# Own slots for the sample's keys and values, and a later place for three norms

## The diff under test

The sample tile's keys and values get slots of their own (`kOR`, `vOR`), which lie over space that is free at that time, and so no longer take a turn in the rings of the prompt tiles. The norms of the first channel-mixer group are recorded behind step B of tiles 5, 6 and 7 and no longer behind step H. And the transfers that fetch their blocks get a `slack` of 14,000 ns, which the scheduler's model adds to `DMA_SLACK` before an engine other than SyncE may use what they bring; this changes the order that it fixes, not any instruction.

```diff
@@ op()
         o.signal = False
+        o.slack = 0.0
@@ schedule(), finish()
                 elif o.dma is not None:
-                    x = now + (0.0 if q.eng == "sp" else self.DMA_SLACK)
+                    x = now + (0.0 if q.eng == "sp" else self.DMA_SLACK + o.slack)
@@ assemble()
     vt2R = Ring("vx", 2, [128, 512], BF16, offset=at["p"] + 2048)
+    kOR = Ring("ko", 1, [128, 512], BF16, offset=at["p"] + 2048)
+    vOR = Ring("vo", 1, [128, 512], BF16, offset=at["p"] + 3072)
     mix_slot(2, at["p"])
@@ mixer_tile(), step V
-            v_, vn = (vt2R if third else vtR).take()
+            v_, vn = (vt2R if third else vtR if kind == "p" else vOR).take()
@@ mixer_tile(), step R
-            k_, kn = ktR.take()
+            k_, kn = (ktR if kind == "p" else kOR).take()
@@ norm2()
             x = got[i] if i < len(got) else fetch2(blk)
+            if pre == "h2T0_":
+                P.bufs[x[1]].w.slack = 14000.0
             nbv, nbn = normed(None, None, x)
@@ the loop over the tiles
-            if step == "H" and n_ in (5, 6, 7):
+            if step == "B" and n_ in (5, 6, 7):
                 norm2(bgroups[0][n_ - 5:n_ - 4], None, "h2T0_", n_ - 5)
```

## What the kernel has to compute

```python
h = rms_norm(x) * (1 + sc1) + sh1
q, fz, i, g, gb, gc, hv = jnp.split(h @ w_in, SPLITS, axis=-1)
logf = jnp.log(lb_h + (1.0 - lb_h) * jax.nn.sigmoid(fz32))
k = (1.0 - lb_h) * jax.nn.sigmoid(-fz32)
o_rec, s_rec_new = hgrn2_chunked(q, k, logf, i, s_rec)      # chunked recurrence, 4 heads of 128 x 128
o_rec = (head_norm(o_rec) * g_onorm) * jax.nn.silu(g)
y_conv, s_conv_new = short_conv(gc * hv, s_conv, w_conv)    # width 3
mix = jnp.concatenate([o_rec, gb * y_conv], axis=-1) @ w_out
x = x + g1 * mix
h2 = rms_norm(x) * (1 + sc2) + sh2
x = x + g2 * (jnp.square(jax.nn.relu(h2 @ w_up)) @ w_down)
y = rms_norm(x) * g_final
```

## The kernel as it stood

| | |
|---|---|
| median of 3 runs | 884.63 us (881.77 to 884.93) |
| profiled execution: its time, its span | 883.94 us, 882.3 us |
| TensorE busy | 815.0 us (92%) |
| VectorE, ScalarE, GpSimd busy | 466.6, 374.5, 173.2 us |
| chain that ended last | PE 71%, DMA 16%, issue 4%, DVE 4%, ACT 3% |

### Profiler output for the unedited kernel

One profiled execution on the slowest core, in us unless ns is written; L12 is line 12 of the kernel. 1 busy time (PEld: TensorE's weight loads), 2 busy tenths in 40 slices (PEclk: granted clock), 3 DMA queues, 4 the chain that ended last, 5 costly groups with the idle time before them and its releaser, 6 DMA issues.

```text
span 882.3 us, 16890 instructions; the slowest of 8 cores (868.9 to 882.3 us)
## 1 busy us (share of the span) xinstructions
PE 815.0 (92%) x5951; PEld 518.9 (59%) x6005; DVE 466.6 (53%) x870; ACT 374.5 (42%) x803; POOL 173.2 (20%) x231
## 2 busy tenths in 40 slices
PE   1478899999959999999999999999999999999996
PEld 1356687677747768666544654565456545654864
DVE  1366897577736989674011763356345624542422
ACT  3257874546637677657501431233223313311412
POOL 3110134343103352311002102101110111011002
PEclk9989999999979999999999999999999999999999
DMA  8999915958965522799995623222231122102001
GB/s 155 192 192 191 202 60 103 211 159 154 205 153 119 169 97 97 168 191 182 192 188 155 214 72 96 81 76 74 83 118 51 49 72 96 36 14 94 26 1 49
DMA packets 27343, 106.71 MB, mean 121 GB/s; under 512 B 3414, under 2 KB 4438, under 8 KB 22268
## 3 DMA queue, kind: packets, MB, share of 16 engines
q0 software_dynamic: 6624, 44.14, 29.8%
q1 hardware_dynamic: 18908, 55.46, 19.2%
q10 hardware_dynamic: 1728, 6.03, 2.2%
HBM read 123.93 MB, written 22.68 MB: 166 GB/s over the span
## 4 chain that ended last, share of the span: by engine, by line
PE 71%; DMA 16%; issue 4%; DVE 4%; ACT 3%; POOL 1%; DVEq 0%; ACTq 0%; POOLq 0%; SPq 0%
PE B L484 69%; DMA wdn<-w_down 10%; DMA xn<-x 4%; DMA win<-w_in 3%; ACT W L511 2%; PE B L495 2%; DVE Sd L518 1%; DVE Ts L518 1%; DVE W L528 0%; ACT A L511 0%; DVE W L522 0%; DVE hT L524 0%; DVE mix L518 0%; DVE W L532 0%; DVE hT L522 0%
## 5 line engine op out<-in xcount | busy, mean ns | idle before, releaser
L484 PE MATMUL B<-h2T,wup 128*128 128x384 bf16 (+1 forms) x1536 | 240.4, 317 | 0.0
L484 PE MATMUL B<-wdn,uT 128*128 128x512 bf16 (+1 forms) x1095 | 234.7, 373 | 2.7 <-DMA wdn<-w_down 1.5
L484 PE MATMUL B<-hT,win 128*128 128x256 bf16 (+1 forms) x1728 | 198.4, 272 | 8.0 <-DMA win<-w_in 6.1
L484 PEld LDWEIGHTS B<-h2T,wup 128*128 128x128 bf16 x1536 | 149.5, 98 | 84.0
L511 ACT ACTIVATE W<-B 128x384 f32<-128x384 f32 (+2 forms) x209 | 103.4, 496 | 190.4 <-PE B L484 164.4
L484 PEld LDWEIGHTS B<-wdn,uT 128*128 128x128 bf16 x1120 | 109.1, 98 | 124.0 <-issue 1.6
L484 PEld LDWEIGHTS B<-hT,win 128*128 128x128 bf16 x1728 | 161.0, 100 | 32.6 <-issue 9.0
L518 POOL TENSOR_TENSOR xr<-xr,W 128x512 f32<-128x512 f32 x63 | 81.3, 1293 | 297.2 <-DVE W L518 261.2
L518 DVE TENSOR_TENSOR uT<-W,B 128x384 bf16<-128x384 f32 (+1 forms) x160 | 83.2, 525 | 72.9 <-ACT W L511 67.2
L518 DVE TENSOR_TENSOR W<-B,Gp 128x512 f32<-128x512 f32 (+1 forms) x65 | 43.7, 678 | 139.8 <-PE B L484 138.6
L511 ACT ACTIVATE W<-xr 128x1024 bf16<-128x1024 f32 (+2 forms) x19 | 18.3, 966 | 140.2 <-POOL xr L518 135.5
(11 more groups left out here) (153 smaller groups left out, 673.9 us busy)
## 6 DMA issues: line engine op xcount, KB each, us to landing
x<-xr SPq DMA_DIRECT2D x17, 512.0 KB, 5.7
xn<-x SPq DMA_DIRECT2D x17, 512.0 KB, 4.0
xr<-x SPq DMA_DIRECT2D x17, 512.0 KB, 3.9
ada<-w_ada POOLq DMA_DIRECT2D x8, 1024.0 KB, 19.0
xr<-xp SPq DMA_DIRECT2D x16, 512.0 KB, 9.1
wup<-w_up POOLq DMA_DIRECT2D x8, 1024.0 KB, 17.0
wdn<-w_down POOLq DMA_DIRECT2D x8, 1024.0 KB, 44.3
yp<-xr SPq DMA_DIRECT2D x15, 512.0 KB, 2.6
```

The lines of the kernel that those rows point to most:

```text
L484: ins = e.matmul(o_, lhsT=l_, rhs=r_, start=st, stop=sp_, skip_group_check=True)
```

## Timing with the edit

New time over old: 0.991, so faster.

The changed kernel takes 876.05 us (median of 5 runs, 875.79 to 877.37) and the kernel before 884.93 us beside it. The ratio is 0.991, 95% interval 0.989 to 0.993: about 8 us faster. On a second chip it was 875.54 us against 881.93 us, ratio 0.993 (0.991 to 0.994).

A forecast was written before the change was run, and what follows sets the result against it. The mixer stage was taken as bound by TensorE and its static schedule's order. 884.6 - 10.8 - 1 leaves 873; core 7's 873.3 plus 1.6 gives 875, plus 1 us for reordering: 876 us, range 869 to 885.

The forecast's parts named there:

- one stop of TensorE: Core 4, mixer stage: TensorE stands still 10.76 us before the state matmuls, behind the copy of the keys and a late fetch.
- 1 us for its clock: Core 4, slice of the stop: granted clock 0.52, but only 3.07 us of TensorE work, costing at most about 1.5 us more.
- the floor: Core 7, without the wait, ends at 873.3 us; plus 1.6 us between span and time gives 875.
- 1 us for reordering: Mixer tiles where TensorE is already busy 99% of the time: 1 us added for the changed order.
- The stop is on the path that sets the end.: The slowest core sets the time: cores 3 and 4 end at 882 us, core 7, without the wait, at 873.3 us.
- the weight loads move forward with the mixer: Behind the last mixer tile: the weight loads were to move forward along with the stall's removal; no size of its own.
- The slack and the later step, taken as one thing: Fetch of x1 block 0: norm one step later plus 14 us slack shrink ScalarE's 10.5 us wait to 0 to 2 us.
- The slots: Sample's keys and values: own slots take two slow-store reads out of the ring, worth 0 to 1 us by themselves.
- The way to the other side: Mixer: xn slot held 14 us longer delays next norm; TensorE waits or last vector chain grows; about 889 us, slower 0.12.

## Review

### Why the forecast was right, and where its reasons were not

**The time.** The forecast was 876 us and the kernel took 876.05 us. It had two sums. One took 10.8 us for one stop of TensorE and 1 us for its clock off the time before and gave 873 us; the other took the span of a core without the stop, core 7's 873.3 us, as the floor, and with 1 us for reordering gave the 876. The stop did go, but the runs don't give it that price.

**The main cause.** Most of the gain hangs on the norm of the sample block being recorded one step later. With that one norm put back, and all else changed, the kernel took 881.00 us against 875.54 us for the changed kernel on the same chip; the kernel before took 881.93 us there: 5.5 of 6.4 us. The time goes to the first down projection, at about 462 us. Fourteen of the sixteen blocks of w_up and w_down are loaded between about 345 and 465 us, in these two kernels with the DMA engines busy 0.97 or more of the time on every core from 370 to 460 us, and TensorE waits for the last of them. That wait was 0 to 1.0 us in the changed kernel (second chip, mean 0.2) and 1.4 to 6.3 us with the sample's norm back (mean 3.3), and the longer waits cost more than themselves, since the matmuls behind them run partly at the lower clock: the 47 or 48 of them took 10.3 to 10.5 us on every core of the changed kernel and 10.3 to 13.5 us with the sample's norm back. From the first up matmul (h2 @ w_up, the first work of the channel mixer) to the end of the span the cores took 496.5 us in the mean in the changed kernel, 500.3 us with the sample's norm back, and 498.8 us before the change.

**"The stop is on the path that sets the end."** It is: from the tile's first output-projection matmul behind 200 us to the first up matmul, the four cores before the change that did not stop took 166.3 to 166.8 us, and core 4, with the stop of 10.8 us, took 179.8 us. But its length does not come off the time, since another brake stands close behind it. With the slack alone the square no longer stands ahead of the copy of the keys, none of the eight cores stops, and the kernel took 879.95 us against 882.08 us. With the state loads cut to an eighth the stop was gone too, in the old order: 880.04 us against 882.08 us. In both, TensorE waited up to 5.8 us for the last block of w_down, and the matmuls behind that wait took up to 13.4 and 13.2 us in place of 10.5. This is the step that failed: the forecast said that the weight loads move forward with the mixer, and took that for the whole stop given back. The loads do start earlier, but their end doesn't come early enough. Why the cores then wait longer for w_down (3.6 and 3.1 us in the mean, 2.2 before) isn't shown; it is not simply that a core without the stop comes there too early, for in the kernel before the four cores that stopped waited 1.5 to 4.3 us for w_down and the other four 0 to 2.7 us.

**The size of the stop.** The forecast took the longest one, 10.8 us on core 4. It depends on how late one fetch of 512 KB lands (31.2 us on core 4) and differs between executions: 3.0, 5.0, 6.4 and 10.8 us on four cores in the first profile, at most 2.4 us on two cores with only the slots changed. Cutting the state loads, with every engine's order kept, brought the fetch of core 4 down to 16.4 us and took the stop away on all cores, so the loads that GpSimd starts hold up the fetch that SyncE started. The Trainium skill, page "DMA: Bandwidth & Descriptors", section "Issuing engines are not separate DMA queues", says that transfers started by SyncE and by GpSimd run on the same 16 DMA engines and interleave; by that the trace agrees. These loads go out on every core, though, and before the change only one core of each pair had the late fetch (cores 1, 3, 4 and 6); what makes it that one stays open.

**The slack and the later step, taken as one thing.** They do different things. The slack alone moves the square of block 0 behind both copies of the keys in ScalarE's order; recording the norm one step later leaves that square where it was. Recording the three norms later alone gave 878.41 us against 882.08 us, more than the slack, with the stop still there (5.0 us on core 0). The spans of all eight cores, over all executions that count, show what each does:

| kernel | executions | span, mean of the cores | span of the slowest core, mean |
|---|---|---|---|
| before | 23 | 874.3 us | 880.6 us |
| slack alone | 10 | 874.5 us | 878.5 us |
| three norms one step later, alone | 5 | 870.5 us | 876.7 us |
| before, second chip | 19 | 874.3 us | 880.7 us |
| changed, second chip | 4 | 871.2 us | 874.0 us |
| changed, sample's norm back, second chip | 9 | 875.1 us | 879.6 us |

The later step makes the cores some 4 us faster in the mean. The slack makes no core faster in the mean; it takes away the stop that singles out the slowest one. So the two are not shares of one sum: 5.5 us is what the sample's norm is worth with the slack in place.

**What the forecast had no term for.** Its reasoning had none for the sample's norm. Its 1 us for reordering was about right for the mixer tiles that it spoke of: from the same output-projection matmul to the first up matmul the cores of the changed kernel took 167.9 to 169.3 us, 1 to 3 us more than the cores without a stop before. The core taken as the floor (core 7 at 873.3 us) waited 2.2 us for w_down itself. So the number came out by luck: the forecast took nearly all of its 8.6 us for the stop, whose removal alone gave 2 us, and most of the rest came from a wait that it did not look at.

**The slots.** The forecast gave them 0 to 1 us. Alone they gave a ratio of 0.999 (0.998 to 1.000): nothing that can be measured.

**The way to the other side.** It was that the fetched block would hold one of two xn slots longer and delay the next tile's norm. The slot was held longer: counted from the same output-projection matmul, the next tile's fetch into it was issued after 54.1 to 55.5 us, and after 44.6 us on the cores without a stop before. But the squares of the next norm came only about 1 us later (70.8 us against 69.6 us on core 0), and TensorE did not wait for that norm's result (hT). What it did wait for between 255 us and the first up matmul was 1.1 us or less each time, 3.2 to 3.9 us in all, against 1.3 to 1.9 us on the cores without a stop before. The delay is there, and small.

**What stays open.** Why the sample's norm in its new place makes the weights come sooner isn't settled. These rows are SyncE's and GpSimd's issues on core 3 with the sample's norm back (first up matmul at 375.52 us):

```profile
356.81 0.32 SPq L546 DMA_DIRECT2D xn<-x  x1
358.76 1.10 POOL L546 DMA_DIRECT2D wup<-w_up  x2
358.89 0.32 SPq L546 DMA_DIRECT2D x<-xr  x1
359.30 0.38 SPq L546 DMA_DIRECT2D xr<-xp  x1
...
365.10 0.32 SPq L546 DMA_DIRECT2D xr<-x  x1
```

and on core 2 of the changed kernel, same chip (first up matmul at 377.56 us):

```profile
358.99 0.57 POOL L546 DMA_DIRECT2D wup<-w_up  x1
360.75 0.85 POOL L546 DMA_DIRECT2D wup<-w_up  x1 [1.19 <-PE B L485]
361.55 0.32 SPq L546 DMA_DIRECT2D xn<-x  x1
361.96 0.48 SPq L546 DMA_DIRECT2D x<-xr  x1
362.53 0.48 SPq L546 DMA_DIRECT2D xr<-xp  x1
...
383.22 0.32 SPq L546 DMA_DIRECT2D xr<-x  x1
```

Counted from the first up matmul, the fetch (xn<-x) goes out at -16.0 us instead of -18.7, the second load of w_up at -18.6 instead of -16.8, and the first read of x1 (xr<-x) at +5.7 instead of -10.4. The table gives, as means over the cores, what each queue moved in the 21 us up to 10 us before that matmul, and when the second load of w_up and this fetch were issued, counted from the matmul:

| kernel | GpSimd's weight queue | SyncE's queue | second load of w_up, fetch | wait for w_down, mean |
|---|---|---|---|---|
| changed, both chips | 2.11 MB | 1.21, 1.20 MB | -18.6, -16.3 and -16.1 us | 0.5, 0.2 us |
| three norms later, alone | 2.01 MB | 1.75 MB | -19.4, -17.1 us | 0.1 us |
| changed, first load of w_up 3 to 4 us later | 1.81 MB | 1.26 MB | -17.7, -17.1 us | 1.1 us |
| before | 1.64 MB | 2.08 MB | -17.0, -18.9 us | 2.2 us |
| slack alone | 1.67 MB | 2.00 MB | -16.8, -18.7 us | 3.6 us |
| slack, first load of w_up 3.6 us earlier | 1.66 MB | 2.14 MB | -16.9, -18.9 us | 3.1 us |
| changed, sample's norm back | 1.61 MB | 2.02 MB | -16.8, -18.7 us | 3.3 us |
| slack, two reads of x1 later | 1.65 MB | 2.05 MB | -17.0, -18.9 us | 3.1 us |

The waits are short where the weight queue has moved more by then. Two single reasons for it were tried, with the rest held: the first of the fourteen weight loads 3.6 us earlier gained nothing over the slack alone (880.21 us against 881.93 us, ratio 0.998, and 0.997 for the slack alone), and two reads of x1 moved 15 to 19 us later gained nothing over it either (880.10 us against 881.29 us). With the three norms later alone the first read of x1 went out as early as at -15.3 us, and the wait was 0.1 us all the same. What is left, and wasn't tried by itself, is the order of two transfers: in the kernels with waits of 0.1 to 1.1 us the second load of w_up is issued ahead of the fetch, and in those with 2.2 to 3.6 us behind it.

### What to carry to other kernels

A wait that is taken away is worth no more than the distance to the next one: before subtracting a stop, look at how long the engine already waits at the next place where it meets transfers that fill the DMA engines, and on how many cores. On several cores, look at the mean span and at the slowest one: taking a stop from the slowest core and making all cores faster are different gains. Where one constant or one recording place changes a static schedule, compare the orders of all engines for each part of the change; here the part that looked like the cure gave 0.3% alone, and putting back one moved norm, of a block outside the stop, took 5.5 of 6.4 us away again. A stop read from a single profile is one sample: the longest was 10.8 us in one execution and 2.4 us in another of a kernel with the same order around it.

### What the runs showed of the hardware that was not expected

In these traces a wait for a late weight block cost up to nearly twice its length, and a short one no more than itself. In the eleven profiled kernels, the 47 or 48 matmuls behind that wait took 10.3 to 10.5 us on every core where it was 2.0 us or less. Where it was 2.05 to 6.3 us they took 11.4 to 13.5 us on most cores and 10.3 to 10.5 us on the others. On core 0 with the slack alone, behind 4.13 us, they took 13.43 us, and the granted clock of the slice was 0.66, so a good part of it at 1.2 GHz:

```profile
460.00:470.00 10.00, 8.10 (x25) 3.10 (x26) 0.69 (x1) 0.00 (x0) 1.32 (x2) 0.66 0.54 141
```

The fetch of block 0, 512 KB by SyncE's queue, showed the cores in pairs (0 and 1, 2 and 3, 4 and 5, 6 and 7). In the kernel before it took 14.4, 14.7, 15.6 and 14.5 us on cores 0, 2, 5 and 7 and 26.2, 25.3, 31.2 and 23.3 us on cores 1, 3, 4 and 6; in the changed kernel 13.7 to 14.5 us and 22.8 to 26.5 us on the same cores. In an execution on another chip, with the slack alone, cores 1, 2, 5 and 7 had it late (22.5 to 26.4 us). Why isn't shown.
